# Second attention: softmax rows divided before they are turned, with the values as the standing operand

### What does this kernel compute?

```
# 8 heads of the first kind (mla), for each head
p = softmax(scores + causal mask, axis=keys)
out = einsum('bhqk,bkhd->bqhd', p, v)          # 64 features a head, each head its own v
# 8 heads of the second kind (dsa): distance penalty, 64 largest of an index score are kept,
p = softmax(sc, axis=keys)
out = einsum('bqhgn,bqnhd->bqhgd', p, v_sel)   # 64 features a head, four heads share a v
mix = concatenate([y_mla, y_dsa]) @ w_o
```

### What was edited?

The rows are scaled on DVE (`head_whole`) between the exponentials and the turn: a reciprocal of the two sums, one multiplication of the 128 x 128 block and one of the 128 x 256 block, in place, for every head; a new semaphore `pn` tells PE that they are done. DVE does head n-1 behind `head_first(n)` and what follows that there. In `head_out` the 64 columns of v now stand, and the turned rows stream past them, so that a head's output is features x tokens; two heads fill the 128 partitions of half a bank. `outputs`, `turn_outputs` and `ytok` go. `heads_copy` copies the banks straight to `yT`.

```
     def head_turn(n):
         b = B[2 + n % 2]
-        e.wait_ge(S.ex, n + 1)
+        e.wait_ge(S.pn, n + 1)
...
     def head_out(n):
-        y, pt, o0 = B[4 + 2 * (n // 8):6 + 2 * (n // 8)], K.HW[4 + n % 4], 64 * (HEADS[n] % 8)
+        h, pt = HEADS[n] % 8, K.HW[4 + n % 4]
+        y = K.heads_bank(n // 8, h // 4)[64 * (h % 2):64 * (h % 2) + 64, 256 * (h // 2 % 2):256 * (h // 2 % 2) + 256]
...
-        mm(y[0][:, o0:o0 + 64], pt[:, 0:128], v0, start=True, stop=True, skip_group_check=True)
-        mm(y[1][:, o0:o0 + 64], pt[:, 128:256], v0, start=True, stop=False, skip_group_check=True)
-        mm(y[1][:, o0:o0 + 64], pt[:, 256:384], v1, start=False, stop=True, skip_group_check=True).then_inc(S.att_o, 1)
-
-    def turn_outputs(g, tt):
-
-        e.wait_ge(S.att_y, 8 + 2 * g + tt + 1)
-        for p in range(4):
-            ins = e.transpose(K.turned(g, tt)[:, 128 * p:128 * p + 128], K.ytok[tt][:, 128 * p:128 * p + 128], ident)
-        ins.then_inc(S.yt, 1)
+        mm(y, v0, pt[:, 0:256], start=True, stop=False, skip_group_check=True)
+        mm(y[:, 128:256], v1, pt[:, 256:384], start=False, stop=True, skip_group_check=True).then_inc(S.att_o, 1)
...
-        elif n == 13:
-            turn_outputs(0, 0)
-            turn_outputs(0, 1)
...
-    turn_outputs(1, 0)
-    turn_outputs(1, 1)
...
     e.wait_ge(S.yc, 3)
+    e.wait_ge(S.att_y, 9)
     for hf in range(2):
         out_step(0, 1, hf).then_inc(S.tok_mm, 1)
-    e.wait_ge(S.att_y, 13)
...
-    def turned_copy(g, tt):
-        e.wait_ge(S.yt, 2 * g + tt + 1)
-        act(K.yT[:, 4 * g:4 * g + 4, 128 * tt:128 * tt + 128], K.turned(g, tt).rearrange("p (a b) -> p a b", a=4),
-            ACT.Copy).then_inc(S.yc, 1)
+    def heads_copy(g, c):
+        e.wait_ge(S.att_o, 8 + 8 * g + 8)
+        act(K.pair(K.yT, 2 * g + c), K.heads_bank(g, c)[:, :], ACT.Copy).then_inc(S.yc, 1)
...
-    def outputs(g):
...
+    def head_whole(n):
+        w, so = K.HW[n % 4], K.st[:, HEADS[n], :]
+        e.wait_ge(S.ex, n + 1)
+        e.reciprocal(so[:, 4:6], so[:, 2:4]).then_inc(S.vec, done.one())
+        e.wait_ge(S.vec, done.n)
+        ts_(w[:, 0:128], w[:, 0:128], so[:, 4:5], None, ALU.mult)
+        ts_(w[:, 128:384], w[:, 128:384], so[:, 5:6], None, ALU.mult).then_inc(S.pn, 1)
...
-        if n == 11:
-            outputs(0)
-    outputs(1)
-    e.wait_ge(S.yt, 4)
-    e.tensor_copy(K.yT[:, 4:8, 128:256], K.turned(1, 1).rearrange("p (a b) -> p a b", a=4)).then_inc(S.att_y, 1)
+        if n:
+            head_whole(n - 1)
+    head_whole(15)
+    e.wait_ge(S.att_o, 24)
+    e.tensor_copy(K.pair(K.yT, 3), K.heads_bank(1, 1)[:, :]).then_inc(S.att_y, 1)
```

More of the change, by code:

```diff
@@ L116 @@
 qb_mm qh_a qh_v qh kvb_mm kh vm
-sc_rd mx ex yt yc tr_mm pt
+sc_rd mx ex pn yc tr_mm pt
 raw up0 tok_mm tok wrg xn fin_mm gz ge mk pos_mm pos gt_t
@@ L233, in lay_scratch @@
         flat = self.qi.rearrange("p a b -> p (a b)")
-        self.ytok = [self.cq.rearrange("p a b -> p (a b)"), flat]
         self.cb16, self.id16 = self.ki[:, 0:192].bitcast(BF16), self.ki[:, 192:256].bitcast(BF16)
@@ L448, in second_bank, with heads_bank @@
         return self.bank[self.second_at[key] % 7]
-    def turned(self, g, tt):
-        return self.bank[(4, 2)[g] + tt]
+    def heads_bank(self, g, c):
+        return self.bank[4 + 2 * g + c]
     def mixed(self, tt, hf):
@@ L1688, in beside @@
         elif n == 13:
-            turned_copy(0, 0)
-            turned_copy(0, 1)
-    def turned_copy(g, tt):
-        e.wait_ge(S.yt, 2 * g + tt + 1)
-        act(K.yT[:, 4 * g:4 * g + 4, 128 * tt:128 * tt + 128], K.turned(g, tt).rearrange("p (a b) -> p a b", a=4),
-            ACT.Copy).then_inc(S.yc, 1)
+            heads_copy(0, 0)
+            heads_copy(0, 1)
+    def heads_copy(g, c):
+        e.wait_ge(S.att_o, 8 + 8 * g + 8)
+        act(K.pair(K.yT, 2 * g + c), K.heads_bank(g, c)[:, :], ACT.Copy).then_inc(S.yc, 1)
     e.wait_ge(S.qh, 4)
@@ L1720, in scalar_program @@
         beside(n)
-    turned_copy(1, 0)
+    heads_copy(1, 0)
     table(ACT.Sqrt)
@@ L2443, in head_first @@
         e.tensor_reduce(so[:, 1:2], b[:, 128:384], AX.X, ALU.max, negate=True).then_inc(S.mx, 1)
-    def outputs(g):
-        eight = slice(8 * g, 8 * g + 8)
-        e.wait_ge(S.ex, 8 * g + 8)
-        e.reciprocal(K.st[:, eight, 4:6], K.st[:, eight, 2:4]).then_inc(S.vec, done.one())
+    def head_whole(n):
+        w, so = K.HW[n % 4], K.st[:, HEADS[n], :]
+        e.wait_ge(S.ex, n + 1)
+        e.reciprocal(so[:, 4:6], so[:, 2:4]).then_inc(S.vec, done.one())
         e.wait_ge(S.vec, done.n)
[L2451 to L2456, removed]
+        ts_(w[:, 0:128], w[:, 0:128], so[:, 4:5], None, ALU.mult)
+        ts_(w[:, 128:384], w[:, 128:384], so[:, 5:6], None, ALU.mult).then_inc(S.pn, 1)
     for n in range(16):
```

### What does the profiler show before the change?

How to read it: one execution, slowest core, us unless ns; L and a number is a source line. 1 busy time by engine, 2 the same in 40 slices (tenths; PEclk the granted TensorE clock), 3 DMA queues, 4 the chain that set the end, 5 groups by cost and what they waited for, 6 DMA issues and landing times.

```text
span 1614.7 us, 19187 instructions
## 1 busy us (share of the span) xinstructions
PE 1560.1 (97%) x7256; PEld 854.0 (53%) x7256; DVE 657.4 (41%) x1435; ACT 340.5 (21%) x658; POOL 0.8 (0%) x5
## 2 busy tenths in 40 slices
PE   5999999999999999899999999999999999999897
PEld 4888888888888886433333333333332333333222
DVE  6667772789820474432222232122222222222213
ACT  4125563433210244311010111010101010011001
POOL 0000000000000000000000000000000000000000
PEclk9999999999999999999999999999999999999999
DMA  9947685457973432599999999999999999999995
GB/s 395 419 151 261 256 308 184 167 213 305 402 289 134 157 106 77 189 415 421 421 421 419 420 421 421 421 421 421 420 421 421 420 421 421 422 421 420 421 421 221
DMA packets 77243, 544.41 MB, mean 337 GB/s; under 512 B 9008, under 2 KB 9520, under 8 KB 11728
## 3 DMA queue, kind: packets, MB, share of 16 engines
q1 hardware_dynamic: 76048, 541.79, 82.7%
q10 hardware_dynamic: 1056, 1.20, 0.2%
q0 software_dynamic: 32, 0.00, 0.0%
HBM read 541.91 MB, written 1.05 MB: 336 GB/s over the span
## 4 chain that ended last, share of the span: by engine, by line
PE 71%; SPq 15%; DMA 7%; DVE 3%; ACT 2%; issue 1%; ACTq 0%; DVEq 0%; POOLq 0%
PE bank L569 19%; PE bank L1186 16%; SPq L510 15%; PE bank L1252 9%; DMA ring<-in_w_mlp 7%; PE bank L766 5%; PE bank L1064 2%; PE bank L1295 2%; PE bank L730 2%; PE bank L1238 2%; PE bank L922 2%; PE bank L683 1%; PE bank L592 1%; PE bank L738 1%; PE bank L1124 1%
## 5 line engine op out<-in xcount | busy, mean ns | idle before, releaser
L1186 PE MATMUL bank<-ring,scr 128*64 128x512 f32 x1968 | 438.3, 594 | 14.6 <-DMA ring<-in_w_mlp 14.1
L569 PE MATMUL bank<-hT,ring 128*128 128x256 f32 x1472 | 322.4, 380 | 0.3
L569 PEld LDWEIGHTS bank<-hT,ring 128*128 128x128 f32 x1472 | 277.7, 190 | 42.8 <-issue 3.7
L1186 PEld LDWEIGHTS bank<-ring,scr 128*64 128x64 f32 x1968 | 135.2, 137 | 291.8 <-issue 242.2
L1252 PE MATMUL bank<-ring,hT 128*64 128x512 f32 x936 | 216.1, 596 | 3.1 <-DMA ring<-in_w_mlp 3.1
L2705 DVE TENSOR_SCALAR scr<-bank 128x256 f32<-128x256 f32 x64 | 27.0, 421 | 352.4 <-PE bank L1186 352.4
L1252 PEld LDWEIGHTS bank<-ring,hT 128*64 128x64 f32 x936 | 63.4, 136 | 127.1 <-issue 117.5
L1794 ACT ACTIVATE scr<-scr 128x256 f32<-128x256 f32 x64 | 26.7, 418 | 479.0 <-DVE scr L2705 479.0
L2582 DVE TENSOR_TENSOR scr<-bank,mc 128x512 f32<-128x512 f32 x33 | 22.8, 692 | 237.2 <-PE bank L1075 237.2
L1941 DVE SCALAR_TENSOR_TENSOR ring<-ring,con 128x1024 f32<-128x1024 f32 x80 | 94.5, 1219 | 0.0
L766 PE MATMUL bank<-scr,ring 128*128 128x256 f32 x384 | 83.1, 379 | 1.6 <-ACT scr L1610 1.6
(11 more groups left out here) (438 smaller groups left out, 1505.5 us busy)
## 6 DMA issues: line engine op xcount, KB each, us to landing
ring<-in_w_mlp SPq DMA_DIRECT2D x362, 1024.0 KB, 26.2
ring<-in_w_in SPq DMA_DIRECT2D x28, 1024.0 KB, 15.8
ring<-in_up SPq DMA_DIRECT2D x24, 1024.0 KB, 7.6
ring<-in_w_ada SPq DMA_DIRECT2D x24, 1024.0 KB, 7.1
con<-in_w_mlp SPq DMA_DIRECT2D x21, 1024.0 KB, 26.2
ring<-in_ada_w SPq DMA_DIRECT2D x16, 1024.0 KB, 5.1
ring<-in_down SPq DMA_DIRECT2D x12, 1024.0 KB, 16.1
ring<-in_ada SPq DMA_DIRECT2D x8, 1024.0 KB, 19.6
```

The source lines that it names most:

```text
L569: ins = mm(b[:, 256 * j:256 * j + 256], v[:, k * 256 + j * 128:k * 256 + j * 128 + 128], rhs[:, k, :], start=(k == 0), stop=(k == 7))
L1186: ins = mm(HID[0][n][64 * hf:64 * hf + 64, :], K.xe[0][x % 2][:, xo:xo + 64], v[:, o0:o0 + 512], start=(x == 0 and k == 0), stop=(k == 7), ...
```

### How long did it take before?

| | us |
|---|---|
| median of three runs | 1617.51 (1616.73 to 1619.5) |
| profiled execution, device time | 1616.52 |
| its span, first to last instruction | 1614.7 |
| outside the span | 1.8 |
| PE busy | 1560.1 (97% of the span) |
| PE weight loads | 854.0 (53%) |
| DVE busy | 657.4 (41%) |
| ACT busy | 340.5 (21%) |
| mean granted TensorE clock | 0.997 of full speed |

### What happened to the run time?

The kernel needs nearly the same time, 0.23% more.

The changed kernel takes 1621.42 us (median of eight runs, 1619.39 to 1624.08; a ninth at 2053.88 us, with a mean granted clock of 0.753, is in no comparison) against 1617.49 us for the kernel before, as run beside it. The ratio is 1.0023 [1.0014, 1.0032]: slower by some 3.7 us (2.3 to 5.2), which is about the 0.2% that I had called no change, and at the upper end of the range. The profiled execution took 1621.22 us, its span is 1619.1 us, 4.4 more than before.

A forecast was written before the change was run, and what follows sets the result against it. The experts run at the rate of their weights, so the heads, bound by PE, move the end. Terms -2.15 + 0.64 + 2.13 give +0.62 us; from the median 1617.51 that forecasts 1618.1 us, range 1615.3 to 1621.4.

The forecast's parts named there:

- The forecast mechanism: In the heads' loop DVE sets the pace from head 8 on and the end gives it back; chance 0.62.
- Each microsecond at the heads moves the end: The experts' stage has no slack, so a microsecond won or lost at the heads moves the end by that microsecond.
- What goes, -2.15: Two groups of eight transposes leave PE, 0.87 us and 1.28 us, with the direct copies hidden: -2.15 us.
- What changes on PE in an output, +0.04 a head, +0.64: Two products streaming 256 and 128 columns replace three of 64: +0.04 us a head, +0.64 for sixteen.
- What is added on DVE, 0.67 a head, reads 1.79 apart: Reciprocal, two scaled blocks and a wait cost DVE 0.67 us a head, so its score reads come every 1.79 us.
- PE waits more, +2.13: In the heads' loop PE waits longer for DVE, adding 2.13 us.
- my own test: PE should wait for DVE ahead of heads 10, 12 and 14, 2 to 3 us in all; otherwise the mechanism is wrong.
- Behind the loop, five outputs, +0.20: From `out_step(0, 0, 0)` on nothing waits for DVE; five more outputs add 0.20 us, making the lag 1.90.
- That the scaling hides: DVE has room for the scaling, so only -1.5 us remain, giving 1616.0 us; chance 0.14.
- DVE far longer: From head 7 to 13 a scaling costs DVE 1.04 us or more; loop loses 3.4 us or more, 1620.9; chance 0.12.
- The clock: PE's waits in the loop make its granted clock fall, costing up to 3.4 us, giving 1621.5; chance 0.06.
- The side estimate of 0.13 and 0.19 us for the two blocks: By the skill's table DVE's two scaled blocks take 0.13 and 0.19 us, lowering the sum by some 0.8 us.

The follow-up runs named there:

- e3: The kernel before with DVE's three scaling instructions a head added, multiplying by ones, and PE's turn waiting for them; 1621.39 us, ratio 1.0020.
- e4: The kernel before with three needless 512-column products on PE between the heads and `out_step(0, 1, 0)`; 1621.74 us, ratio 1.0029.
- e1: The changed kernel with 128 columns standing in every output, v beside 64 columns of zeros; 1618.48 us, ratio 1.0003.
- e2: The changed kernel without the scaling on DVE, so outputs are not divided by the sums; one run, 1620.0 us.
- e5: The changed kernel with the two multiplications a head on POOL and only the reciprocal on DVE; 1621.25 us, ratio 1.0018.
- e6: The changed kernel with v beside zeros (128 columns standing) and the multiplications on POOL; 1616.95 us, ratio 0.9990.
- e8: The kernel before with four needless 512-column products on PE between the heads and `out_step(0, 1, 0)`; 1622.11 us, ratio 1.0024.

### Why was the prediction right or wrong, point by point?

The time lies at the upper end of the range, and that it lies there at all is luck: the range was made wide for a longer DVE and for a clock that falls in the loop, and neither came. By the chances it belongs to the tail "slower than 1620.7" (0.19); the tails were put at 1614.3 and 1620.7 and the ends of the range at 1615.3 and 1621.4, which do not fit each other. The forecast mechanism, PE held back by DVE, is not what made this kernel slower.

- *Each microsecond at the heads moves the end*: right within a microsecond. In e3's profile the 2.97 us of the heads are still 2.98 ahead of the last group of products. But the experts' stage is not as rigid as I said: the lag changes in it by between -1.0 us (the changed kernel) and +0.3 (e4). And both traces do not run alike behind the heads: router +1.7, experts -1.0, last group +1.6, the rest -0.3.
- *What goes, -2.15*: right. No turned outputs and no wait remain; `out_step(0, 1, 0)` follows without a gap, so ACT's and DVE's direct copies hide. In e1 the end has the length that this term gives it.
- *What changes on PE in an output, +0.04 a head, +0.64*: **this step failed.** I summed the streamed columns and took the weight loads to be hidden, as they were for three products with 128 columns standing. The bounds of -0.01 to +0.05 left the change of the standing width out altogether, at no cost and without a reason. By the table an output costs +0.16 (12.77 against 10.18 over 16), the turn behind it +0.06, the work around it +0.07: +0.29 a head, +4.60 in all. e1, by the width and its zeros, brings it down to +0.9 in all, 0.06 a head.
- *The trace of before had the price.* PE and its loads there, in the experts, where two transposes (128 columns standing) lie between products with 64:

```profile
704.37 0.20 PEld L1070 LDWEIGHTS bank<-con,scr 128*128 128x128 f32 x2 [0.81 <-issue]
704.37 0.44 PE L1070 MATMUL bank<-con,scr 128*128 128x128 f32 x2
704.74 0.20 PEld L1186 LDWEIGHTS bank<-ring,scr 128*64 128x64 f32 x4 [0.17 <-issue]
704.74 3.65 PE L1186 MATMUL bank<-ring,scr 128*64 128x512 f32 x16
```

  Both loads start with their products, and the two transposes take 0.37 us where I reckoned 0.22. The Trainium skill, "TensorE: Matmul & The Clock Gate", Part 3, "The mechanism", lets PE pull a load ahead of products under way if it goes to other rows of the array or to a spare buffer of weights. Here the loads of equal shape are pulled ahead (604.76 ahead of 604.87), those that change from 128 to 64 columns or back are not.
- *Not the width alone.* The heads of the kernel before show the same at equal width, where the scores of the second kind stand with 64 rows among blocks of 128 (PE starts at 613.93, 614.26 and 614.79):

```profile
613.93 0.30 PEld L861 LDWEIGHTS bank<-scr 64*128 64x128 f32 x4
614.15 0.31 PEld L864 LDWEIGHTS bank<-scr 64*128 64x128 f32 x4
614.79 0.31 PEld L873 LDWEIGHTS bank<-con,scr 128*128 128x128 f32 x3 [0.33 <-issue]
```

  The load that goes from 128 to 64 rows starts with its products, the next one of 64 rows 0.11 us ahead, the one back to 128 rows with its products again. So what changes between neighbours is better called the shape of the standing block. Loads of 96 rows among 128 are pulled ahead (605.82, products at 605.98), so not every change of rows counts.
- *What is added on DVE, 0.67 a head, reads 1.79 apart*: right (0.66, 1.78).
- *PE waits more, +2.13*: near for what DVE does to a PE with short outputs (e1: +1.56), wrong for this kernel: its waits in the loop are 0.51 us, where they were 0.52. Part of the difference to e1 is the 0.2 us for the way from DVE or ACT to PE, a term that no row of the prediction shows: it takes 0.05 (DVE's read ends at 615.67, 0.55 behind 615.12, and PE starts at 615.72). By my own test (PE waits for DVE in the loop, 2 to 3 us) the mechanism was wrong here. A slower PE reaches each wait later, so that its own length hides most of the wait; that in the loop the longer of the two counts, not their sum, is my reading of e1 and e2. The lag at `out_step(0, 0, 0)` is therefore 2.06 us (625.51 against 623.45), near the 1.70 forecast.
- *Behind the loop, five outputs, +0.20*: this is where the failed step came out. From `out_step(0, 0, 0)` to `out_step(0, 1, 0)` it is 19.54 us (625.51 to 645.05); forecast were 19.22 - 1.28 + 0.20 = 18.14, which e1 shows. The 1.40 between them are five outputs at some 0.28.
- The sum: -2.15 + 4.60 - 0.01 = +2.44, where -2.15 + 0.64 + 2.13 = +0.62 stood.
- *The rivals.* That the scaling hides is nearly so in the changed kernel, but for a reason that I did not have (PE is slower), and without the gain that I gave it. DVE far longer is refuted. The clock: it did not fall in the loop. It fell once more in the router's stretch, where it costs 1.70 us in the profile, and once more in the last group of products, where it costs 1.6.
- The side estimate of 0.13 and 0.19 us for the two blocks would lower the sum by seven times 0.14 us, so by 1.0 and not 0.8. Nothing else rests on it.

What stays open is what lies behind the heads. The two comparisons of runs give 3.7 us (2.3 to 5.2) and 2.9 (1.5 to 4.4), the heads 2.44. The second low stretch in the router is in both profiles of the changed kernel and in e2's, in no profile of e1, e3, e5, e6, e8 or of the kernel before. It is not lateness as such (e8 is later than e4 and lost less beyond its delay), nor 64 standing columns alone (e5 has them). The slow last group (5.44 us) is in both profiles of the changed kernel and in those of e1, e6 and e8, so it does not follow from the change either. Whether the change brings these stretches on, or only meets them more often, these runs do not settle: there is one profile of each kernel and two of the changed one.

### What carries over to other kernels?

When operands change sides, price the weight loads and not only the streamed columns: look in the trace for a place where the shape of the standing block changes between neighbours, and see whether the load still starts ahead of its products. If it does not, padding the standing operand to its neighbours' shape can be the cheaper form. And where two engines hand work to each other in a loop, costs added on both need not add up: run each alone before summing them. And when a profile's span is to be split, follow the lag from mark to mark to the end, since stages can give back as well as take.

### What was not expected of the hardware?

- In the rows shown, loads for f32 products start ahead of their products between standing blocks of equal shape, and not where the block goes from 128 to 64 columns or rows, or back; a visit of two products to 64 columns among 128 costs 0.29 us in all, by the table above.
- POOL takes 0.60 and 0.92 us for the multiplications that take DVE 0.29 and 0.35 us (e5).
- Where the low clock falls behind the heads, and how long it stays (6.8, 10.2, or 3.4 and 6.8 us), differs between kernels whose heads end a microsecond or two apart, and so does the clock of the last group of products (3.81 or 5.44 us).
